# Projection stage: VectorE's weight split placed between the two jobs of a unit

### What does this kernel compute?

```python
h = _rms_norm(x, norm1_w) * (1.0 + sc1) + sh1
proj = h @ w_in                                  # 1024 x 2304
q, k, v, rq, rk, rv, gf, gb, fx = jnp.split(proj, split_pts, axis=-1)
...                                              # q/k norms, rotary, attention, two retention scans
four = _fourier_mix(fx)                          # 2-D DFT
mixed = jnp.concatenate([attn, ret, four], axis=-1) @ w_out
x = x + g1 * mixed
...                                              # gated ConvFFN, second residual
```

### Which lines change?

In the loop over the projection units, VectorE's `split(L, u + 1)` moves from ahead of both jobs to between the work for the first job and the work for the second. The loops of ScalarE, TensorE and SyncE and all instructions themselves stay as they are.

```diff
                 for u in range(U_GF):
                     if u == U_DFT:
                         keys_decayed(0)
-                    split(L, u + 1)
                     for t in range(2):
                         j = 2 * u + t
+                        if t == 1:
+                            split(L, u + 1)
                         if u == U_DFT:
                             if t == 1:
                                 masked(0, 1)
```

### Where does the old version spend its time?

One profiled execution on the slowest core, in us unless ns is written; L12 is line 12 of the kernel. 1 busy time (PEld: TensorE's weight loads), 2 busy tenths in 40 slices (PEclk: granted clock), 3 DMA queues, 4 the chain that ended last, 5 costly groups with the idle time before them and its releaser, 6 DMA issues.

```text
span 1726.4 us, 30706 instructions
## 1 busy us (share of the span) xinstructions
PE 1671.2 (97%) x11901; PEld 1526.6 (88%) x11901; DVE 960.5 (56%) x1444; ACT 591.3 (34%) x1062; POOL 163.7 (9%) x140
## 2 busy tenths in 40 slices
PE   5999999999999999999999999999999999999998
PEld 4888885499999999999988888747999999999997
DVE  4325547757654663466563255687576466536655
ACT  5413226426322331233262132553543233213322
POOL 2010006600000000000001000362000000000000
PEclk9999999999999999999999999999999999999999
DMA  9554501033333223222234533102121312222222
GB/s 320 193 189 156 180 2 56 1 104 99 91 120 123 78 75 122 60 78 79 76 107 147 193 137 122 56 1 79 53 72 61 110 54 80 86 73 73 73 74 74
DMA packets 174341, 169.58 MB, mean 98 GB/s; under 512 B 10383, under 2 KB 160997, under 8 KB 173345
## 3 DMA queue, kind: packets, MB, share of 16 engines
q1 hardware_dynamic: 171456, 159.55, 29.1%
q0 software_dynamic: 2784, 8.65, 1.4%
HBM read 159.78 MB, written 8.39 MB: 97 GB/s over the span
## 4 chain that ended last, share of the span: by engine, by line
PE 83%; DVE 7%; DMA 3%; ACT 2%; issue 2%; SPq 1%; DVEq 0%; POOLq 0%; POOL 0%; ACTq 0%
PE psum L561 83%; DMA m_stage<-in_w_mod_dram 2%; DVE mx L2150 1%; SPq L455 1%; ACT w_hi L1423 1%; DMA m_first<-in_w_mod_dram 1%; DMA w_stage<-in_w_in_dram 1%; DVE w_lo L1853 1%; ACT hf L1726 1%; DVE r_bc L2167 1%; DMA w_stage<-in_dft_dram 0%; SPq L448 0%; DVE nbx L2162 0%; DVE o_raw L2174 0%; DVE x L2333 0%
## 5 line engine op out<-in xcount | busy, mean ns | idle before, releaser
L561 PE MATMUL psum<-act_hi,w_hi 128*128 128x320 f32 x2048 | 501.8, 315 | 8.6 <-DVE act_lo L2185 4.2
L561 PE MATMUL psum<-act_lo,w_hi 128*128 128x320 f32 x2048 | 492.1, 310 | 0.0
L561 PE MATMUL psum<-act_hi,w_lo 128*128 128x320 f32 x2048 | 492.0, 310 | 0.0
L561 PEld LDWEIGHTS psum<-act_hi,w_hi 128*128 128x128 f32 x2048 | 348.9, 189 | 22.8 <-issue 14.6
L561 PEld LDWEIGHTS psum<-act_lo,w_hi 128*128 128x128 f32 x2048 | 350.6, 189 | 0.0
L561 PEld LDWEIGHTS psum<-act_hi,w_lo 128*128 128x128 f32 x2048 | 350.4, 189 | 0.0
L1423 ACT ACTIVATE w_hi<-w_stage 128x1024 fp32r<-128x1024 f32 x186 | 187.6, 1047 | 192.2 <-PE psum L561 121.3
L1853 DVE TENSOR_TENSOR w_lo<-w_stage,w_hi 128x1024 fp32r<-128x1024 f32 x192 | 227.6, 1222 | 40.9 <-ACT w_hi L1423 35.2
L561 PE MATMUL psum<-g_hi,w_hi 128*128 128x320 f32 x704 | 171.4, 310 | 0.0
L561 PE MATMUL psum<-g_hi,w_lo 128*128 128x320 f32 x704 | 170.7, 309 | 0.0
L561 PE MATMUL psum<-g_lo,w_hi 128*128 128x320 f32 x704 | 170.7, 309 | 0.0
(11 more groups left out here) (277 smaller groups left out, 1949.6 us busy)
## 6 DMA issues: line engine op xcount, KB each, us to landing
w_stage<-in_w_up_dram SPq DMA_DIRECT2D x176, 256.0 KB, 3.6
m_stage<-in_w_mod_dram SPq DMA_DIRECT2D x64, 512.0 KB, 4.7
w_stage<-in_w_down_dram SPq DMA_DIRECT2D x80, 256.0 KB, 3.4
w_stage<-in_w_in_dram SPq DMA_DIRECT2D x72, 256.0 KB, 5.6
m_first<-in_w_mod_dram SPq DMA_DIRECT2D x8, 1024.0 KB, 12.1
w_stage<-in_w_out_dram SPq DMA_DIRECT2D x32, 256.0 KB, 3.6
m_next<-in_w_mod_dram POOLq DMA_DIRECT2D x16, 512.0 KB, 5.3
x_keep<-x SPq DMA_DIRECT2D x2, 2560.0 KB, 12.2
```

The costliest lines, as they stand in the source:

```text
L561: return pe.matmul(out, lhs, rhs, start=start, stop=stop, skip_group_check=True)
```

### What were the times without the change?

| | before |
|---|---|
| time, median of 3 runs | 1735.9 us (1732.04 to 1738.32) |
| profiled execution | 1728.16 us, span 1726.4 us |
| PE (TensorE) busy | 1671.2 us, 97% |
| DVE (VectorE) busy | 960.5 us, 56% |
| ACT (ScalarE) busy | 591.3 us, 34% |
| chain that ended last | PE 83%, DVE 7%, DMA 3% |
| PE idle before `m_stage` products, released by the load | 7.7 us in all |
| one half's `w_lo` on DVE, 128x1024 | 1222 ns mean, 192 of them |

### What was expected?

TensorE was taken to set the time. Waits of 2.2 + 1.1 = 3.3 us a layer, 6.6 us in two, less about 1 us returned by modulation tiles, made 1741.5 us, between 1736.5 and 1746.

### What happened to the run time?

The kernel now needs 0.6% more time.

The changed kernel takes 1743.61 us (1742.36 to 1744.44, 4 runs) beside 1733.97 us for the kernel before: a ratio of 1.006 with a 95% interval of [1.0036, 1.0084], or 9.6 us more. In a second comparison it was 1743.64 us beside 1733.34 us, 1.0071 [1.0052, 1.0089]. The profiled execution took 1744.44 us.

A forecast was written before the change was run, and what follows sets the result against it.

The forecast's parts named there:

- unit rv: Split of unit fx, behind VectorE's long first-job work, ends near 171.4 us; TensorE waits about 2.2 us a layer.
- The second wait, 1.1 us: End of unit fx: modulation add behind the DFT unit's split starts at 189.6, PSUM place returns late; about 1.1 us a layer.
- The return of 1 us from the modulation tiles: Later weight loads leave modulation tiles more bandwidth, returning about 1 us of the 7.7 us TensorE waits for them.
- The way to 1734 us: Strongest other outcome: most modulation waits vanish, fx waits partly made up, 1734 us; no separate chance given.
- nothing would be gained in front: Where the split stood in front, VectorE mostly waited anyway, idle 4.82 us until ScalarE's exponentials at 159.01; gain close to nothing.

### Why was the prediction right, and what was mis-sized?

The forecast was 1741.5 us, 5.6 us above the 1735.9 us then known; measured were 1743.61, 9.6 us above the kernel before. Direction and places were right, the size too small: 5.6 us of change were forecast. That the time itself came within 2.1 us is in part luck, since the forecast started from 1735.9 us, 1.9 above the kernel before as measured in the end.

- **Main cause: unit rv.** Most of the added time, about 3.7 of 4.8 us a layer, comes from here: the wait and the half clock behind it. The prediction said that the split of unit fx, now behind VectorE's long work for the first job of unit rv, would end at 171.4 us and hold TensorE 2.2 us. It ended at 171.86, and TensorE waited 2.4 us in layer 0 and 2.2 in layer 1. With the split put back in front in this one unit, the kernel took 1737.53 us (1.0021 of the kernel before, against 1.0060 and 1.0071 with all units moved). With this one unit moved alone it took 1746.42 (1.0078), part of which is a further wait of 2.2 us in layer 0 that the changed kernel does not have.
- **The term that was missing: TensorE's clock behind the wait.** The prediction counted the waits alone. After standing still through that wait TensorE ran at 0.50 of its clock, 1.2 GHz, for 3.4 us, and the first token tile of unit fx took 4.61 us, not 3.05: about 1.5 us more per layer. With half of that split in front the wait was 0.7 to 0.8 us, the granted clock stayed at 1.00 and the tile took 3.11 us (1738.1 us in all). That kernel was 5.5 us faster than the changed one beside it, of which the shorter waits are 2.9. With 16 products put into the full wait the clock stayed at 1.00 and the tile took 3.13 us. The time of this kernel, 1746.28 us, did not fall; in its profile TensorE waited 3.3 us for a modulation tile elsewhere, and why is open. The Trainium skill says in "TensorE: Matmul & The Clock Gate", section "HAM oscillation — how this bites in real kernels", that time at half clock costs half of itself. The trace agrees: half of 3.4 us is 1.7, and the tile lost 1.56.
- **The second wait, 1.1 us, was sized right.** At the end of unit fx the modulation add stood behind the split of the DFT unit, and TensorE waited there 1.55 us for its PSUM place instead of 0.41. From the first tile's end to its next long run of products it took 1.13 us more: 172.40 to 187.79 us before, 176.61 to 193.13 after. The waits for VectorE's hand-backs in that stage of layer 0 rose from 2.7 to 3.9 us. The Trainium skill's page "TensorE: Matmul & The Clock Gate", section "Architectural detail: the array is 16× 32×32, not 1× 128×128", calls VectorE's queue strict FIFO. The trace agrees: the add, whose input was ready at 191.58 us, began at 192.76, when the split ended.
- **The return of 1 us from the modulation tiles did not come.** TensorE waited 7.7 us for them before, 8.4 after (7.6 in a second profile of the changed kernel). The way to 1734 us, that most of these waits vanish, fell with it.
- **That nothing would be gained in front was right at the place it named.** VectorE's reciprocal behind the exponentials began at 159.01 before and 159.22 after.
- **The sum.** 2.2 us of wait, 1.5 us at half clock and 1.1 us of second wait are 4.8 us a layer, 9.6 us in two. That this equals the measured 9.6 us is chance in its last digits: the interval reaches from 6.2 to 14.6 us. With the split back in front in units rv and fx and moved in the other six, the kernel took 1731.67 us, 0.9989 [0.9969, 1.0009] of the kernel before: the six cost nothing that can be told.

### What carries over to other kernels?

On an engine that runs in order, ask of each moved instruction which hand-back now stands behind it and when the bottleneck engine wants it; put work whose result is wanted later behind it. An instruction that must itself wait long does not belong ahead of a hand-back that is wanted soon. Add to a wait of TensorE what the clock costs behind it, read from the granted clock of the stretch that follows: here it made a wait of 2.2 us cost 3.7. The same reading found a wait that was there all along: with the rotary step ahead of the modulation add, VectorE handed its PSUM place back in time, and the kernel before fell from 1733.34 to 1724.11 us (0.9959 [0.9940, 0.9977]).

### What did the runs show of the hardware that was not expected?

- Waits of 2.0 to 2.5 us at the start of unit fx, with nothing put into them, were followed by half clock in both layers of all four profiles that have them; waits of 0.7 and 0.8 us there were not. In the changed kernel two waits of 0.3 and 0.6 us for modulation tiles stand just ahead of the long one.
- Taking away two waits of 2.0 us on VectorE's rotary step gave back 7 to 9 us, more than the waits themselves. With the wait, half clock followed at 16 of 20 places in ten profiles, mostly for 6.8 us, of which half, 3.4 us, is lost; without it, at none of four places in two profiles. That fits the rest, but it is not shown: no run was made to part the two, and the profiled execution of the kernel before has no half clock behind this wait in layer 0 and 3.4 us in layer 1.
- A later load was free until an instruction waiting for it was put ahead of a hand-back: with the split of the DFT weights in front and the one of unit fx late, VectorE waited 3.11 and 2.08 us for the halves and TensorE 1.7 us for the copy behind.
